# One gate for the special tokens, and squares moved ahead of the scaling in the input loop

## The chip, the cores and the metric

The kernel runs on the 8 cores of one Trainium2 chip, one launch, with the same program on every core and no exchange between them. Each core takes one half of the sequence of one of four batches. The metric is the device time of the slowest core in microseconds, and the median of the runs is compared.

## The reference, cut to what matters

```python
def reference(x, meta_tokens, norm_mix_g, w_in, ...):      # x (4, 4096, 1024), 16 meta tokens in front
    z = _rms_norm(h, norm_mix_g)
    p = z @ w_in                                            # 1024 -> 512 value | 512 gate | 512 ssm_u
    conv_out = silu(layer_norm(conv31(value * sigmoid(gate))))
    ssm_out = s5_mixer(ssm_u)                               # two directions, 64 states x 32 groups, then GLU
    h = h + concat(conv_out, ssm_out) @ w_out
    h = h + relu(_rms_norm(h) @ w_ff1) ** 2 @ w_ff2
    return _rms_norm(h)[:, 16:, :]
```

## The kernel before, in words

A core owns 2048 positions. For the state that comes in from the other side it also needs the 2048 positions of the far half, and 32 special positions (the meta tokens and the border rows). So its input is 33 tiles (`TILES`): tile 0 holds the 32 special rows, tiles 1 to 16 are the far half, tiles 17 to 32 its own. A tile is 128 rows of 1024 float32, 512 KB.

The program of each engine is written out by hand, and what orders one engine against another is semaphores: `at("name", key)` waits until the signal of that name and key, `so_far("name")` until all of that name that were signalled up to this place in the program. The stages are the input loop, the gates and the scan, the convolution, the SSM output, the GLU, the output projection and the feed-forward.

**The input loop** is where most of the change lies. For iteration n each engine has its part:

- SyncE (`sync_program`) loads tile n+4 into one of four buffers `XT` (`load`, L1535), once `z` of tile n has been written; in between it writes u chunks to memory (`u_write`), reads them back in another layout (`u_read`), and bounces the special rows (`special_bounce`), all on one queue in program order.
- ScalarE (`scalar_program`) does, in this order: `z_copy(n)` (L674, the transposed tile out of PSUM, odd tiles and those under 7), `scaled(n+1)` (L664, `z = x * rstd` into one of two buffers `ZT`), `square(n+2)` (L659, sum of squares into `ss`; the squares themselves are thrown away, into `ZT[n % 2]`, so that it waits for the transposes of tile n), `u_copy(n-6)` (L680), and by the tables `WB_AT` and `WINV_AT` some `wb_copy` (L687) and the scaling of one slice of `winv` (L753). `scaled(n+1)` needs `rstd(n+1)` of GpSimd.
- GpSimd (`gpsimd_program`) does one or two steps of the weight generator `weights()` (products of 128x1088 elements, L1380), by the table `W_AT`, and then `rstd(n+2)` (L1385 and a power on L1380), which needs `square(n+2)`. `W_AT` has no step at n = 25 and 26.
- TensorE (`tensor_program`) does `transposes(n)` (L283), which need `scaled(n)` and the copy of tile n-1 out of the one bank they use, `u_chunk(n-5)` (L306), and by its own `WB_AT` some `wb_rows(j)` (L323), eight transposes into one bank, so that `wb_rows(j)` waits for `wb_copy(j-1)`. At n = 23 to 26 there are two `v_far` each as well.
- VectorE copies the even tiles from 8 on, and makes the state tables.

After the loop TensorE does the last u chunks, three gates and `v_own`, whose results ScalarE and VectorE copy to `vo`. From the last such copy (L769) on, GpSimd runs a scan (`scan_local`, `scan_carry`, `scan_corr` over units 20 to 32) and then builds the convolution weights of quarter 4 (`cd_p`), for which `conv_pair(8)` waits. Meanwhile TensorE does the other gates: `gate_and_value(v)` makes gate and value of one chunk in two PSUM banks, `sigmoid(v)` on ScalarE and `gated(v)` on VectorE multiply them. Of the 20 entries of `VGC`, the entries 3 to 6 are the four channel quarters of the special rows, 32 columns each.

```python
            A.activation(ZT[n % 2][:nr, :], XT[n % 4][:nr, :], AF.Square, scale=1.0 / 32.0, accum_out=ss[n % 4][:nr, 0:1])
            A.activation(ZT[n % 2][:nr, :], XT[n % 4][:nr, :], AF.Identity, scale=ss[n % 4][:nr, 1:2])
        WB_AT = {8: (0, 1), 9: (2,), 10: (3,), 12: (4, 5), 13: (6,), 18: (7,), 19: (8,), 20: (9,), 21: (10,), 22: (11,), 23: (12, 13), 24: (14,)}
        W_AT = [2, 2, 2, 2, 2, 2, 1, 2, 1, 2, 1, 2, 1, 2, 1, 2, 1, 2, 1, 2, 2, 2, 1, 2, 1, 0, 0, 2, 1, 2, 1]
```

Of the kernel before, what the change touches and what calls it, by code (L numbers as in the profile page):

```python
# [7 lines left out]
BF16 = mybir.dt.bfloat16  # L8
# [3 lines left out]
D = 1024  # L12
# [38 lines left out]
def _emit(nc, known):  # L51
# [103 lines left out]
    ZT = [sb("zt%d" % i, [128, D], BF16, VV2 + 12288 + 2048 * i) for i in range(2)]  # L155
    zsl = sb("zsl", [128, 4, 8, 512], BF16, ZS)
# [51 lines left out]
    VGC = [("own", 0, 0), ("own", 1, 0), ("own", 2, 0)] + [("sp", 0, c) for c in range(4)] + \  # L208
          [("own", j % 4, j // 4) for j in range(3, 16)]
    VGB = [(1, 5)] * 3 + [(2, 3), (0, 1), (2, 3), (0, 1)] + [((0, 1), (2, 3))[j % 2] for j in range(13)]  # L210
# [6 lines left out]
    GB = [(4, 5, 2, 3), (0, 1, 6, 7)]  # L217
    STK = ["st0"] * 16 + ["st1"] * 4 + ["st2"] * 12
# [54 lines left out]
    def tensor_program(T):  # L273
# [96 lines left out]
        def gate_and_value(v):  # L370
            kind, b, c = VGC[v]
            n = 32 if kind == "sp" else 512
# [247 lines left out]
        for v in range(3, 20):  # L620
            gate_and_value(v)
# [31 lines left out]
    def scalar_program(A):  # L653
        def square(n):
            nr = nr_of(n)
            A.wait_ge(*at("xt_in%d" % (n % 4), n))
            if n >= 2:
                A.wait_ge(*at("zT_mm", n - 2))
            A.activation(ZT[n % 2][:nr, :], XT[n % 4][:nr, :], AF.Square, scale=1.0 / 32.0, accum_out=ss[n % 4][:nr, 0:1]).then_inc(*sig("sq", n))  # L659

        def scaled(n):
            nr = nr_of(n)
            A.wait_ge(*at("rstd", n))
            A.activation(ZT[n % 2][:nr, :], XT[n % 4][:nr, :], AF.Identity, scale=ss[n % 4][:nr, 1:2]).then_inc(*sig("z", n))  # L664

# [24 lines left out]
        def sigmoid(v):  # L690
            n = 32 if VGC[v][0] == "sp" else 512
# [1076 lines left out]
```

## Time and profile before

| | |
|---|---|
| median of 3 runs | 879.0 us (878.77 to 880.67) |
| the profiled execution | 880.37 us |
| span of its slowest core, core 4 | 879.1 us (the eight: 870.8 to 879.1) |
| between span and time | 1.3 us |
| TensorE busy | 767.5 us (87%) |
| VectorE, ScalarE, GpSimd busy | 493.1, 360.6 and 396.3 us |
| granted TensorE clock, mean | 0.972 |

The span of the slowest core and the 1.3 us around it make the time. TensorE is busy nearly throughout from about 210 us on; in the first 200 us no engine is, and the work passes from one to another. Start times below are microseconds from the start of the span of core 4.

### The profile page before, as it was taken

The page shows a single profiled execution, that of the slowest core. Times are in us where ns is not written, and L with a number is a line of the kernel's source. Part 1 is how long each engine was busy: PE and PEld are TensorE (multiplying, and loading weights), DVE is VectorE, ACT ScalarE, POOL GpSimd, SP SyncE. Part 2 cuts the span into 40 slices and gives each one's busy share as a digit, 9 for nine tenths or more (in the row PEclk, how much of TensorE's full clock was granted, in tenths as well). Part 3 has the DMA queues.
Part 4 walks back from the last instruction along what each step waited for, and adds up shares of the span by engine and source line. Part 5 has one row for each costly group of instructions (what it writes and reads, how often), then busy time and mean ns, then how long its engine had stood idle before and what let it go on. Part 6 is the DMA issues. An engine that isn't in the chain of part 4 may idle for free.

```text
span 879.1 us, 14794 instructions; the slowest of 8 cores (870.8 to 879.1 us)
## 1 busy us (share of the span) xinstructions
PE 767.5 (87%) x4643; PEld 384.4 (44%) x4712; DVE 493.1 (56%) x938; ACT 360.6 (41%) x592; POOL 396.3 (45%) x432
## 2 busy tenths in 40 slices
PE   0456667688988998799999999999999999999995
PEld 0323334345445585255544444444444444444442
DVE  4846875867888886456443534434243343433576
ACT  4978987633134548466611121111211112111553
POOL 3787894966899643000233333333323233232221
PEclk9988989999999999899999999999999999999998
DMA  8569986782239936892060603306033060230143
GB/s 234 164 185 219 195 162 134 142 107 48 77 87 99 132 96 181 215 257 70 1 97 0 97 1 45 52 1 97 0 42 56 1 96 1 37 61 1 72 168 145
DMA packets 62716, 85.15 MB, mean 97 GB/s; under 512 B 7824, under 2 KB 45840, under 8 KB 62640
## 3 DMA queue, kind: packets, MB, share of 16 engines
q1 hardware_dynamic: 46512, 60.93, 29.8%
q0 software_dynamic: 14544, 19.79, 15.4%
q10 hardware_dynamic: 1584, 3.48, 1.1%
q8 instruction: 40, 0.66, 0.3%
q14 instruction: 36, 0.29, 0.1%
HBM read 85.56 MB, written 18.40 MB: 118 GB/s over the span
## 4 chain that ended last, share of the span: by engine, by line
PE 68%; POOL 11%; issue 8%; ACT 7%; SPq 2%; DVE 2%; DMA 1%; ACTq 0%; POOLq 0%; DVEq 0%
PE p_pb L557 25%; PE p_pb L570 25%; PE p_pb L530 6%; SPq L1587 2%; ACT s_zt L659 2%; PE p_pb L306 2%; PE p_pb L476 2%; POOL s_ct L1380 2%; POOL s_cw L1380 1%; ACT s_wb L687 1%; ACT s_zt L664 1%; PE p_pb L385 1%; PE p_pb L427 1%; POOL s_pst L1305 1%; PE p_pb L437 1%
## 5 line engine op out<-in xcount | busy, mean ns | idle before, releaser
L875 DVE TENSOR_TENSOR s_h<-s_h,p_pb 128x512 f32<-128x512 f32 x280 | 189.8, 686 | 255.0 <-PE p_pb L570 245.2
L1380 POOL TENSOR_TENSOR s_hid<-s_rl 128x512 bf16<-128x512 f32 x128 | 132.3, 1038 | 320.7 <-ACT s_rl L843 320.7
L557 PE MATMUL p_pb<-s_zf,s_w1c 128*128 128x512 bf16 x1002 | 224.9, 379 | 1.2
L570 PE MATMUL p_pb<-s_w2c,s_hid 128*128 128x512 bf16 x1005 | 225.0, 379 | 1.0
L843 ACT ACTIVATE s_rl<-p_pb 128x512 f32<-128x512 f32 x128 | 75.9, 596 | 317.3 <-PE p_pb L557 308.0
L570 PEld LDWEIGHTS p_pb<-s_w2c,s_hid 128*128 128x128 bf16 x1024 | 100.2, 98 | 120.9 <-issue 0.6
L557 PEld LDWEIGHTS p_pb<-s_zf,s_w1c 128*128 128x128 bf16 x1024 | 100.0, 98 | 120.2
L306 PE MATMUL p_pb<-s_zsl,s_winu 128*128 128x512 bf16 x243 | 67.9, 426 | 13.0 <-ACT s_ust L680 10.8
L385 PE MATMUL p_pb<-s_zsl,s_winv 128*128 128x512 bf16 x250 | 55.9, 379 | 5.6 <-DVE s_usc L1083 3.9
L283 PE MATMUL p_pb<-s_ident,s_zt 128*128 128x128 bf16 (+1 forms) x264 | 24.0, 244 | 40.5 <-ACT s_zt L664 39.9
L664 ACT ACTIVATE s_zt<-s_xt,s_ss 128x1024 bf16<-128x1024 f32 (+1 forms) x33 | 38.0, 1153 | 21.2 <-POOL s_ss L1380 21.2
L306 PEld LDWEIGHTS p_pb<-s_zsl,s_winu 128*128 128x128 bf16 x256 | 25.9, 107 | 43.7 <-issue 25.4
L385 PEld LDWEIGHTS p_pb<-s_zsl,s_winv 128*128 128x128 bf16 x256 | 24.6, 98 | 36.2 <-issue 7.7
L283 PEld LDWEIGHTS p_pb<-s_ident,s_zt 128*128 128x128 bf16 (+1 forms) x264 | 18.9, 111 | 48.6 <-issue 48.1
L1380 POOL TENSOR_TENSOR s_cw<-s_ct,s_ct 128x1088 bf16<-128x1088 f32 x16 | 39.9, 2495 | 0.6
L530 PE MATMUL p_pb<-s_wout,s_mixc 128*128 128x512 bf16 x124 | 33.7, 389 | 6.5 <-DMA s_mixc<-scr_yc 6.3
L1380 POOL TENSOR_TENSOR s_ct<-s_pwre,s_cmat 128x1088 f32<-128x1088 f32 x16 | 34.3, 2147 | 2.9 <-ACT s_winu L741 1.5
L659 ACT ACTIVATE s_zt<-s_xt 128x1024 bf16<-128x1024 f32 (+1 forms) x33 | 34.6, 1048 | 1.9 <-PE p_pb L283 1.2
L1380 POOL TENSOR_TENSOR s_ct<-s_pwim,s_cmat 128x1088 f32<-128x1088 f32 x16 | 34.3, 2146 | 0.0
L530 PE MATMUL p_pb<-s_wout,s_mixs 128*128 128x512 bf16 x125 | 33.5, 389 | 0.2
L875 DVE TENSOR_TENSOR s_zf<-p_pb,s_pv 128x1024 bf16<-128x1024 bf16 x16 | 19.6, 1225 | 24.9 <-PE p_pb L539 24.9
L875 DVE TENSOR_TENSOR s_wsr<-p_pb,s_wt 128x512 bf16<-128x512 f32 x32 | 20.7, 681 | 15.2 <-PE p_pb L323 15.2
(201 smaller groups left out, 954.9 us busy)
## 6 DMA issues: line engine op xcount, KB each, us to landing
s_xt<-xl SPq DMA_DIRECT2D x32, 512.0 KB, 7.3
s_h<-xl SPq DMA_DIRECT2D x16, 512.0 KB, 14.2
s_w1c<-w_ff POOLq DMA_DIRECT2D x8, 1024.0 KB, 11.9
s_w2c<-w_ff POOLq DMA_DIRECT2D x8, 1024.0 KB, 11.3
out<-s_h SPq DMA_DIRECT2D x15, 512.0 KB, 2.6
s_wstv<-w_in SPq DMA_DIRECT2D x4, 1024.0 KB, 8.7
s_kf<-scr_rs SPq DMA_DIRECT2D x8, 384.0 KB, 18.9
s_wstu<-w_in SPq DMA_DIRECT2D x4, 512.0 KB, 12.2
```

The costliest lines, as they stand in the source:

```text
L283: i = T.transpose(pbv[:, k * 128:k * 128 + nr], ZT[n % 2][:nr, k * 128:(k + 1) * 128], ident[:nr, :nr])
L306: mm = T.matmul(pb[i % 2][:], winu[:, k, c * 128:(c + 1) * 128], zrhs(kind, b, k), start=(k == 0), stop=(k == 7))
L385: mm = T.matmul(pb[VGB[v][half]][:, 0:n], winv[:, k, (1 - half) * 512 + c * 128:(1 - half) * 512 + (c + 1) * 128], zrhs(kind, b, k), start ...
L476: mm = T.matmul(byj[:, m], cw[64 * gi:64 * gi + 64, u, ri, e0:e0 + 8, :], st[64 * gi:64 * gi + 64, u, ri, :], start=False, stop=n == 8 and ...
L530: mm = T.matmul(pb[OPB[t % 3][half]][:, :], src[:, k % 4, t * 128:(t + 1) * 128], wout[:, k, half * 512:(half + 1) * 512], start=(k == 4), ...
L557: mm = T.matmul(pb[f][:, :], w1c[fc % 2][:, k, f * 128:(f + 1) * 128], zf[:, k, b * 512:(b + 1) * 512], start=(k == 0), stop=(k == 7))
L570: mm = T.matmul(pb[4 + n % 4][:, :], hid[step % 2][:, f, ti * 128:(ti + 1) * 128], w2c[fc % 2][:, f, half * 512:(half + 1) * 512], start=f ...
L659: A.activation(ZT[n % 2][:nr, :], XT[n % 4][:nr, :], AF.Square, scale=1.0 / 32.0, accum_out=ss[n % 4][:nr, 0:1]).then_inc(*sig("sq", n))
L664: A.activation(ZT[n % 2][:nr, :], XT[n % 4][:nr, :], AF.Identity, scale=ss[n % 4][:nr, 1:2]).then_inc(*sig("z", n))
L843: A.activation(rl[f % 2][:], pb[f][:, :], AF.Relu).then_inc(*sig("relu", (step, f)))
L875: return V.tensor_tensor(o, a, b, op=op)
L1380: return G.tensor_tensor(o, a, b, op=op)
```

## The change

Four parts, all before 260 us of the span.

1. For tiles 6 to 22 (`SQ_OWN`) `square(n+2)` stands at the head of iteration n, and `z_copy(n)` and `scaled(n+1)` at its end, behind `u_copy`, `wb_copy` and the slice of `winv`. The squares go to a buffer of their own, `sqt`, in space that the loaded `wstu` leaves and that `vf` takes later, so the wait for the transposes is gone, and one for `winu` and for the square before is there. The first `far_copy` of VectorE waits for square 22.
2. For the other tiles `square(n+2)` and `scaled(n+1)` change places.
3. `scaled(n)` waits for the transposes of tile n-2 itself, since the square no longer does it.
4. The special rows' four entries of `VGC` become one: gate and value of the four quarters, 64 matmuls of 32 columns, then one sigmoid of 128 columns and one product. The own chunks take the entries 4 to 16.

```diff
+    sqt = sb("sqt", [128, D], BF16, VV1 + 8704)
...
-    VGC = [("own", 0, 0), ("own", 1, 0), ("own", 2, 0)] + [("sp", 0, c) for c in range(4)] + \
+    VGC = [("own", 0, 0), ("own", 1, 0), ("own", 2, 0)] + [("sp", 0, 0)] + \
           [("own", j % 4, j // 4) for j in range(3, 16)]
-    VGB = [(1, 5)] * 3 + [(2, 3), (0, 1), (2, 3), (0, 1)] + [((0, 1), (2, 3))[j % 2] for j in range(13)]
+    VGB = [(1, 5)] * 3 + [(2, 3)] + [((0, 1), (2, 3))[j % 2] for j in range(13)]
...
+    SQ_OWN = range(6, 23)
...
-                was = {1: 0, 2: 1, 4: 2, 5: 3, 6: 4, 7: 6, 8: 5}.get(v, v - 2)
+                was = {1: 0, 2: 1, 4: 2}.get(v, v - 2)
...
+            cs = [(cc, slice(32 * cc, 32 * cc + 32)) for cc in range(4)] if kind == "sp" else [(c, slice(0, 512))]
             for half in range(2):
-                for k in range(8):
-                    mm = T.matmul(pb[VGB[v][half]][:, 0:n], winv[:, k, (1 - half) * 512 + c * 128:(1 - half) * 512 + (c + 1) * 128], zrhs(kind, b, k),
-                                  start=(k == 0), stop=(k == 7))
+                for cc, cols in cs:
+                    for k in range(8):
+                        mm = T.matmul(pb[VGB[v][half]][:, cols], winv[:, k, (1 - half) * 512 + cc * 128:(1 - half) * 512 + (cc + 1) * 128], zrhs(kind, b, k),
+                                      start=(k == 0), stop=(k == 7))
...
         def square(n):
             nr = nr_of(n)
             A.wait_ge(*at("xt_in%d" % (n % 4), n))
-            if n >= 2:
+            if n >= 2 and n not in SQ_OWN:
                 A.wait_ge(*at("zT_mm", n - 2))
-            A.activation(ZT[n % 2][:nr, :], XT[n % 4][:nr, :], AF.Square, scale=1.0 / 32.0, accum_out=ss[n % 4][:nr, 0:1]).then_inc(*sig("sq", n))
+            if n in SQ_OWN:
+                A.wait_ge(*so_far("winu"))
+                A.wait_ge(*so_far("sq"))
+            junk = sqt if n in SQ_OWN else ZT[n % 2]
+            A.activation(junk[:nr, :], XT[n % 4][:nr, :], AF.Square, scale=1.0 / 32.0, accum_out=ss[n % 4][:nr, 0:1]).then_inc(*sig("sq", n))
 
         def scaled(n):
             nr = nr_of(n)
             A.wait_ge(*at("rstd", n))
+            if n >= 2:
+                A.wait_ge(*at("zT_mm", n - 2))
...
         for n in range(NT):
-            z_copy(n)
-            if n + 1 < NT:
-                scaled(n + 1)
-            if n + 2 < NT:
+            if n + 2 in SQ_OWN:
                 square(n + 2)
+            else:
+                z_copy(n)
+                if n + 2 < NT:
+                    square(n + 2)
+                if n + 1 < NT:
+                    scaled(n + 1)
...
+            if n + 2 in SQ_OWN:
+                z_copy(n)
+                scaled(n + 1)
...
             if i == 0:
                 V.wait_ge(*at("cw", 8))
+                V.wait_ge(*at("sq", 22))
```

ScalarE in iterations 12 and 13 of the input loop before (`s_xt1` is the buffer of tile 13, `s_xt2` that of 14, `s_xt3` that of 15; `s_zt` the scaled tile, `s_ss` the sums, `p_pb4` the bank of the transposes):

```order
L664 ACTIVATE s_zt1_112<-s_xt1_108,s_ss1_56 128x1024
L659 ACTIVATE s_zt0_111,s_ss2_57<-s_xt2_109 128x1024
L680 CAST s_ust2_122<-p_pb0 128x512
L687 COPY s_wb1_92<-p_pb6 128x4x2x128 x2
L753 ACTIVATE s_winv_116<-s_wstv1_119,s_pv_44 128x1024
L674 COPY s_zsl_113<-p_pb4 128x8x128
L664 ACTIVATE s_zt0_111<-s_xt2_109,s_ss2_57 128x1024
L659 ACTIVATE s_zt1_112,s_ss3_58<-s_xt3_110 128x1024
L680 CAST s_ust3_123<-p_pb1 128x512
L687 COPY s_wb1_92<-p_pb6 128x4x2x128
```

and the same two iterations in the change (L666 is the square, L673 the scaling, L683 the copy of the transposes, L689, L696 and L765 the three others):

```order
L666 ACTIVATE s_sqt_113,s_ss2_57<-s_xt2_109 128x1024
L689 CAST s_ust2_123<-p_pb0 128x512
L696 COPY s_wb1_92<-p_pb6 128x4x2x128 x2
L765 ACTIVATE s_winv_117<-s_wstv1_120,s_pv_44 128x1024
L673 ACTIVATE s_zt1_112<-s_xt1_108,s_ss1_56 128x1024
L666 ACTIVATE s_sqt_113,s_ss3_58<-s_xt3_110 128x1024
L689 CAST s_ust3_124<-p_pb1 128x512
L696 COPY s_wb1_92<-p_pb6 128x4x2x128
L683 COPY s_zsl_114<-p_pb4 128x8x128
L673 ACTIVATE s_zt0_111<-s_xt2_109,s_ss2_57 128x1024
```

Between the scaling of tile 13 and that of 14 stood the square of 14; now the square of 15 stands there, and the copies of u and wb and the slice of winv are those of one iteration later.

TensorE from the end of `v_own`, with what the first matmul of each piece waits for, before:

```order
L385 MATMUL p_pb<-s_zsp,s_winv 128x32 [waits vo_a]
L385 MATMUL p_pb<-s_zsp,s_winv 128x32 x15
L385 MATMUL p_pb<-s_zsp,s_winv 128x32 [waits sg,vgx]
L385 MATMUL p_pb<-s_zsp,s_winv 128x32 x15
L385 MATMUL p_pb<-s_zsp,s_winv 128x32 [waits sg,vgx]
L385 MATMUL p_pb<-s_zsp,s_winv 128x32 x15
L385 MATMUL p_pb<-s_zsp,s_winv 128x32 [waits sg,vgx]
L385 MATMUL p_pb<-s_zsp,s_winv 128x32 x15
L385 MATMUL p_pb<-s_zsl,s_winv 128x512 [waits sg,vgx]
L385 MATMUL p_pb<-s_zsl,s_winv 128x512 x15
```

and in the change:

```order
L388 MATMUL p_pb<-s_zsp,s_winv 128x32 [waits vo_a]
L388 MATMUL p_pb<-s_zsp,s_winv 128x32 x63
L388 MATMUL p_pb<-s_zsl,s_winv 128x512 [waits sg,vgx]
L388 MATMUL p_pb<-s_zsl,s_winv 128x512 x15
```

The 64 small matmuls are the same, without the three waits between them; ScalarE and VectorE have three instructions fewer each.

## Rows read from the trace of the kernel before

**Rows 1.** The page's chain of work that ended last, shares by engine

```profile
PE 68%; POOL 11%; issue 8%; ACT 7%; SPq 2%; DVE 2%; DMA 1%; ACTq 0%; POOLq 0%; DVEq 0%
```

**Rows 2.** Busy time by stretch: PE, PEld, DVE, ACT, POOL, clock, DMA share, GB/s

```profile
46.20:126.80 80.60, 49.33 (x340) 27.33 (x347) 54.19 (x122) 67.72 (x91) 68.38 (x58) 0.87 0.85 198
170.00:204.00 34.00, 29.40 (x368) 17.21 (x368) 23.30 (x57) 15.10 (x35) 20.37 (x10) 1.00 0.65 93
```

**Rows 3.** ScalarE's waits from 46.2 to 126.8 us: total us, times, longest

```profile
ACT s_zt L664 <- POOL s_ss L1380: 9.2, 6, 2.9
ACT s_zsl L674 <- PE p_pb L283: 2.7, 3, 1.3
ACT s_wb L687 <- PE p_pb L323: 2.1, 2, 1.2
```

**Rows 4.** GpSimd's waits for the squares, 35 to 134 us, then 134 to 152 us

```profile
POOL s_ss L1385 <- ACT s_zt L659: 8.7, 9, 3.2
...
POOL s_ss L1385 <- ACT s_zt L659: 11.7, 3, 6.6
```

**Rows 5.** ScalarE in order of time, iterations 12 and 13: start, us, idle before

```profile
76.51 1.15 ACT L664 ACTIVATE s_zt<-s_xt,s_ss 128x1024 bf16<-128x1024 f32 x1 [0.94 <-POOL s_ss L1380]
77.57 1.04 ACT L659 ACTIVATE s_zt<-s_xt 128x1024 bf16<-128x1024 f32 x1
...
78.61 0.56 ACT L680 CAST s_ust<-p_pb 128x512 bf16<-128x512 f32 x1
79.07 1.01 ACT L687 COPY s_wb<-p_pb 128x1024 bf16<-128x1024 bf16 x1
81.33 1.01 ACT L687 COPY s_wb<-p_pb 128x1024 bf16<-128x1024 bf16 x1 [1.25 <-PE p_pb L323]
...
84.50 1.01 ACT L674 COPY s_zsl<-p_pb 128x1024 bf16<-128x1024 bf16 x1 [1.11 <-PE p_pb L283]
85.41 1.15 ACT L664 ACTIVATE s_zt<-s_xt,s_ss 128x1024 bf16<-128x1024 f32 x1
```

**Rows 6.** TensorE in order of time: wb rows, a tile's transposes, one u chunk

```profile
72.00 0.61 PE L323 MATMUL p_pb<-s_ident,s_wsr 128*128 128x128 bf16 x8
73.26 0.61 PE L283 MATMUL p_pb<-s_ident,s_zt 128*128 128x128 bf16 x8 [0.65 <-ACT s_zt L664]
74.67 1.89 PE L306 MATMUL p_pb<-s_zsl,s_winu 128*128 128x512 bf16 x8 [0.80 <-ACT s_ust L680]
```

**Rows 7.** ScalarE's scaling of tile 7, and SyncE's issue of loads 9 and 10

```profile
46.26 1.15 ACT L664 ACTIVATE s_zt<-s_xt,s_ss 128x1024 bf16<-128x1024 f32 x1 [2.55 <-POOL s_ss L1380]
...
44.95 0.85 SPq L1535 DMA_DIRECT2D s_xt<-xl  x2
```

**Rows 8.** Issue to landing of L1535: all loads, the two at 45, that at 71.2

```profile
DMA to landing us min/median/max: 3.9/7.3/12.9
...
DMA to landing us min/median/max: 5.2/5.6/6.0
...
DMA to landing us min/median/max: 12.1/12.1/12.1
```

**Rows 9.** Iterations 26 and 27: ScalarE's scaling of tile 27, GpSimd's rstd of tile 28

```profile
149.03 1.15 ACT L664 ACTIVATE s_zt<-s_xt,s_ss 128x1024 bf16<-128x1024 f32 x1 [0.71 <-POOL s_ss L1380]
...
151.37 0.22 POOL L1385 TENSOR_SCALAR s_ss<-s_ss 128x1 f32<-128x1 f32 x1 [2.44 <-ACT s_zt L659]
```

**Rows 10.** End of v_own: ScalarE's last copies, and GpSimd before its scan

```profile
201.41 3.41 ACT L769 COPY s_vo<-p_pb 128x256 f32<-128x256 f32 x12 [0.85 <-PE p_pb L365]
...
204.26 0.54 POOL L1476 DMA_DIRECT2D s_cwx<-cwx  x1 [12.55 <-PE p_pb L365]
205.10 0.83 POOL L1305 TENSOR_TENSOR s_pst<-s_vo,s_pxre 128x384 f32<-128x384 f32 x1 [0.29 <-ACT s_vo L769]
```

**Rows 11.** The special gates on VectorE and TensorE, and conv_pair(8)

```profile
L1079 DVE TENSOR_TENSOR s_stsp<-p_pb,s_sgt x4: 294/295/300, 205.1 to 206.8; 128x32 bf16<-128x32 f32 x4
...
207.50 13.76 PE L385 MATMUL p_pb<-s_zsl,s_winv 128*128 128x512 bf16 x62 [0.91 <-DVE s_stsp L1079]
...
284.31 1.26 PE L427 MATMUL p_pb<-s_uc,s_cd 128*128 128x256 bf16 x10 [1.37 <-POOL s_cd L1380]
```

More of the change, by code:

```diff
@@ L371, in gate_and_value @@
             kind, b, c = VGC[v]
-            n = 32 if kind == "sp" else 512
             if v == 0:
@@ L391, in strip_set @@
                 T.wait_ge(*at("cw", 15))
-                T.wait_ge(*at("vgx", 18))
+                T.wait_ge(*at("vgx", 15))
             elif p4 == 1:
-                T.wait_ge(*at("vgx", 19))
+                T.wait_ge(*at("vgx", 16))
             else:
@@ L619, in tensor_program @@
             v_own(i)
-        for v in range(3, 20):
+        for v in range(3, 17):
             gate_and_value(v)
@@ L690, in sigmoid @@
         def sigmoid(v):
-            n = 32 if VGC[v][0] == "sp" else 512
+            n = 128 if VGC[v][0] == "sp" else 512
             A.wait_ge(*at("vg_gate", v))
@@ L769, in scalar_program @@
                 A.copy(vo[:, 2 * i + x].rearrange("p r (j b) -> p r j b", j=8), src).then_inc(*sig("vo_a", (i, x)))
-        for v in range(3, 20):
+        for v in range(3, 17):
             sigmoid(v)
@@ L1076, in gated @@
             if kind == "sp":
-                if c == 0:
-                    V.wait_ge(*at("ssp_w", "u"))
-                V.tensor_tensor(stsp[:, :, c, :].rearrange("p s k -> p k s"), pb[vb][:, 0:32].rearrange("p (k s) -> p k s", k=4),
-                                sgt_of(v)[:, 0:32].rearrange("p (k s) -> p k s", k=4), op=ALU.mult).then_inc(*sig("vgx", v))
+                V.wait_ge(*at("ssp_w", "u"))
+                V.tensor_tensor(stsp[:].rearrange("p s c k -> p c k s"), pb[vb][:, 0:128].rearrange("p (c k s) -> p c k s", c=4, k=4),
+                                sgt_of(v)[:, 0:128].rearrange("p (c k s) -> p c k s", c=4, k=4), op=ALU.mult).then_inc(*sig("vgx", v))
                 return
@@ L1163, in vector_program @@
         V.tensor_copy(mask_ps, maskf[:]).then_inc(*sig("scan_tab"))
-        for v in range(3, 7):
+        for v in range(3, 4):
             gated(v)
@@ L1175, in vector_program @@
         sc = scan()
-        for v in range(7, 20):
+        for v in range(4, 17):
             advance(sc, 6)
@@ L1628, in sync_program @@
         c_write(2)
-        S.wait_ge(*at("vgx", 6))
+        S.wait_ge(*at("vgx", 3))
         S.wait_ge(*at("spec_u", 1))
         special_bounce("c")
-        for v in range(7, 20):
+        for v in range(4, 17):
             c_write(v)
```

## The prediction

> **What bounds the kernel now.** I read the spans of the cores first (core 4, the slowest, 879.1 us), then the chain that ended last, then busy time by stretch, and then the waits of ScalarE and GpSimd in the input loop. The chain gives TensorE 68% of the span, GpSimd 11% and ScalarE 7% [rows 1]. TensorE's part is the feed-forward and everything after the convolution, where the change has no hand. ScalarE's part is the input loop; GpSimd's is the loop and, above all, its scan, which begins with the last copy of `v_own` at 205.1 us, having waited 12.55 us for it [rows 10], and holds the path until `conv_pair(8)` at 284.31 us, which waits 1.37 us for GpSimd's weights [rows 11]. So each microsecond by which `v_own` ends earlier should come off the whole, and the question is what the input loop gains.
>
> In the middle of the loop (46.2 to 126.8 us, from the scaling of tile 7 to that of tile 23) ScalarE is busy 67.7 of 80.6 us and GpSimd 68.4 [rows 2]: two nearly full engines that wait for each other. ScalarE waits 9.2 us for `rstd`, 2.7 for transposes and 2.1 for wb rows [rows 3], 14.0 in all. GpSimd waits 8.7 us for squares from 35 to 134 us, and 11.7 us in three waits between 134 and 152 [rows 4], where its table gives it no weight step and `v_far` is in the loop. The reader should see why both wait: a square is made only one iteration before its `rstd` is due, and GpSimd puts one or two products of over 2 us in front of it. Where GpSimd has two, ScalarE waits; where ScalarE has two wb copies and a slice of winv, GpSimd waits.
>
> **Part 1, the squares ahead.** ScalarE's work stays the same, instruction for instruction. What changes is that the square after `scaled(n+1)` is that of tile n+3, not n+2, so `rstd` has one iteration more. In the stretch of rows 2 neither engine's full load reaches 80.6 us, so with this slack ScalarE's waits for `rstd` go nearly whole: 9.2 us. The 4.8 us of waits for TensorE change form, and the new order adds waits. Its new waits, one by one:
>
> - wb copies ahead of the scaling. At n = 8, 12 and 19 a `wb_copy` needs rows that TensorE makes only after the transposes and the u chunk of the same iteration: 0.61 + 1.89 + 0.61 us and some 0.3 us of handing over, 3.4 us after the scaling ends [rows 6]. ScalarE is there after a square (1.04), a u copy (0.46) and at n = 8 and 12 a first wb copy (0.90) [rows 5]: 2.4 us, or 1.5 at n = 19. That leaves waits of 1.0, 1.0 and 1.9 us; I add 0.8 at n = 8, where matmuls run at the lower clock more often. 4.7 us, and now `scaled` and so TensorE's next transposes stand behind each. Before, the second wb copy at n = 12 cost 1.25 us and the copy behind it 1.11 [rows 5].
> - Load 9. SyncE issues it at 44.95 us behind the bounce of the special rows [rows 7], and it lands 5.6 us later [rows 8], at 50.5. The bounce starts with a copy that now stands ahead of a tile's copy and a scaling, so I take 1.5 us off: 49.0. ScalarE wants this tile after the scaling of tile 7, at 47.4 [rows 7]: a wait of 1.6 us, between 0 and 3.1.
> - The other loads. A load still starts when its buffer's tile is scaled, but its square is wanted two iterations later, not three: about 9.5 us after the scaling ends at the new pace, against 15 before. The median landing of 7.3 us still fits, and the one of 12.1 us does not [rows 8]. At its place, where the iterations are long (8.9 us between the scalings of tiles 13 and 14 [rows 5]), I count 1.3 us.
> - Leaving the moved order at n = 21 and 22, ScalarE waits for transposes behind a wb row: 2.1 us, of the size of two of the waits in rows 5.
>
> Together 9.7 us in place of 14.0: **4.3 us gained** by the scaling of tile 23. The bounds: at best ScalarE waits so little that GpSimd is full, and its 8.7 us of waiting [rows 4] are the gain; at worst load 9 costs 3.1, the three wb waits 2.3 each and the late load 2.5, 14.6 us in all with the 2.1, and 0.6 us is lost.
>
> The Trainium skill, "DMA: Bandwidth & Descriptors", Rules for kernel authors, says to issue a transfer early and to wait for it late. This part does the opposite for 17 tiles; held to that rule alone, the gain would be what the slow case below gives.
>
> **Parts 2 and 3, square before scaling elsewhere.** At n = 0 to 3 the order costs TensorE a tile by 1.05 us, but GpSimd's first product waits for `winu`, and ScalarE's work up to that is the same sum: nothing. From n = 23 on, a square comes 1.05 us earlier and the scaling as much later. The scaling of tile 27 waited 0.71 us for `rstd`, and `rstd` of tile 28 waited 2.44 us for its square [rows 9]; from there GpSimd has no wait in the loop. I take 1.4 us: the 2.44 less the 1.05 by which the scaling is later, which delays `v_far` and a product that waits for it. Bounds: 0 and 2.4. The added waits inside `scaled` are for transposes of two tiles before, done by then: nothing.
>
> **Does it arrive?** After the last scaling TensorE is busy 29.4 of 34 us up to `v_own`'s end [rows 2], so this stretch is as long as before and only moves. GpSimd finishes its products before and waited 12.55 us there [rows 10]; it moves along. From 205 us the scan, the convolution and all behind it follow in a chain of waits. I pass the gain on in full.
>
> **Part 4, one gate.** Three waits between the small matmuls and the one of 0.91 us behind them go, with three products of 0.295 us on VectorE [rows 11]: about 1.5 us for TensorE. It then waits longer for GpSimd at 284.31, where it has 1.37 us to spare already: counted at nothing. Were GpSimd not late there, it would be worth up to 1.5 us. At worst nothing is lost, since no instruction is added.
>
> **Sum.** 4.3 + 1.4 = 5.7 us. The profiled execution took 880.37 us, so 874.7; it is 1.4 above the median of the runs shown, 879.0, and against that the forecast is **873.3 us**.
>
> **The rivals.**
>
> *GpSimd becomes the bound.* Loads land in time and the wb waits fall where ScalarE has slack anyway. The gain is GpSimd's 8.7 us and the 2.44 us [rows 4, 9], 11.1: **867.9 us**. For it speaks that GpSimd is a little fuller than ScalarE, 68.4 us against 67.7 [rows 2]; against, that ScalarE's waits now stand in one serial order with TensorE's work.
>
> *Waits exchanged.* The worst case above, a loss of 0.6, with nothing from part 2: **879.6 us**, and with a part of either, 877 to 880. For it speaks that iteration 12 already has as much waiting for TensorE as for GpSimd [rows 5].
>
> *Loads late, the slow side.* The mechanism is the buffer of the tile: its load starts when it is scaled, lands, then comes the square at the head of the queue, behind it u and wb copies and the next scaling, which frees the next buffer. That loop covers three tiles and takes the landing and some 4.5 us (scaling 1.15, issue and handing over 0.4, square 1.04, u copy 0.46, and 1.4 for the mean of wb, winv and tile copies) [rows 5]. Three tiles took 3 x 80.6 / 16 = 15.1 us before, so it loses from a mean landing of 10.6 us on. At 11.6 us it costs a third of a microsecond in each of 16 tiles, 5.3 us, less the 1.4 of part 2: +3.9, **882.9 us**. For it speaks the DMA engines' share of 0.85 over the stretch [rows 2] and landings up to 12.9 us [rows 8]; against it the median of 7.3. This is also where the skill's rule above leads.
>
> That the change does not do what it says is no case of its own: the order of instructions shows the squares one tile ahead.
>
> **Chances.** A measurement of this kernel tells a difference from none at about 0.2%, 1.8 us. My forecast 0.58, GpSimd the bound 0.14, waits exchanged 0.18, loads late 0.10. Faster by over 0.2% holds the first nearly whole, the second, and a third of the exchange: 0.77. The same: most of the exchange, 0.12. Slower: late loads and a little, 0.11. The range leaves out late loads (0.10) and half of the second case (0.07): 868 to 880.5.
>
> **What would show it.** ScalarE's waits for `rstd` between the scalings of tiles 7 and 23 fall from 9.2 us to under 2, GpSimd's for squares before 134 us from 8.7 to under 4. New are a wait of the square for its load, at most 4 us in all and first at tile 9, and longer waits for wb rows at n = 8, 12 and 19. The scaling of tile 23 comes near 122.5 instead of 126.86, the start of GpSimd's scan near 199.5 instead of 205.1, and all stretches behind are as long as they were. The special gates take one piece of TensorE and the next gate follows without a wait, while `conv_pair(8)` waits some 2.9 us. Wrong would be: many waits of squares for loads with landings near 10 us; ScalarE idle for TensorE as long as it was for GpSimd; or a scan that starts earlier while the convolution does not.

## The result and the profile after

The changed kernel takes 877.1 us (median of 20 runs), the kernel before on the same chip 879.9 (20 runs): ratio **0.9968, 95% interval 0.9958 to 0.9979**, 2.8 us faster. The forecast was 5.7 us. Two of the changed kernel's 20 runs (925.9 and 982.7 us) fell in a slow state, in which four cores show a lower granted clock, and the ratios here and below leave such runs out. In a later comparison on another chip (e12) the same kernel gave 0.9939 (0.9922 to 0.9956). The two intervals do not overlap, so all that can be said of the gain is 0.3 to 0.6%, and small differences below are only read between kernels that ran on one chip.

The profiled execution took 875.58 us. The spans of its eight cores, which lay within 8.3 us before, now lie within 12.7:

```profile
core 0: 867.6 us, clock 0.979
core 1: 863.3 us, clock 0.978
core 2: 874.3 us, clock 0.969
core 3: 867.9 us, clock 0.981
core 4: 871.3 us, clock 0.977
core 5: 864.6 us, clock 0.979
core 6: 861.6 us, clock 0.980
core 7: 872.2 us, clock 0.975
```

The other runs look the same: over the 18 the spans lie 12.6 us apart on average, against 7.3 to 8.8 for the kernel before, by chip. So one core can't stand for the kernel. I read the slowest, core 2, and the fastest, core 6, both from the scaling of tile 7 to that of tile 23. Busy time there (PE, PEld, DVE, ACT, POOL, clock, DMA share, GB/s), core 2 and then core 6, against [rows 2]:

```profile
45.62:130.47 84.85, 52.66 (x348) 28.79 (x349) 53.13 (x123) 67.06 (x91) 70.86 (x58) 0.84 0.77 194
```
```profile
45.41:119.96 74.55, 48.84 (x342) 26.80 (x349) 54.44 (x123) 66.84 (x91) 70.76 (x58) 0.90 0.79 209
```

The work is the same on both, the idle time of ScalarE is 17.8 us on one and 7.7 on the other. Its groups with their waits (busy us, mean ns | idle before), core 2, answering to [rows 3]:

```profile
L673 ACT ACTIVATE s_zt<-s_xt,s_ss 128x1024 bf16<-128x1024 f32 x17 | 19.7, 1158 | 1.8 <-POOL s_ss L1395 1.8
L666 ACT ACTIVATE s_sqt<-s_xt 128x1024 bf16<-128x1024 f32 x14 | 14.8, 1060 | 8.5 <-DMA s_xt<-xl 8.4
L696 ACT COPY s_wb<-p_pb 128x1024 bf16<-128x1024 bf16 x11 | 11.3, 1024 | 6.2 <-PE p_pb L325 6.2
...
L683 ACT COPY s_zsl<-p_pb 128x1024 bf16<-128x1024 bf16 x8 | 8.1, 1014 | 0.9 <-PE p_pb L285 0.9
...
L666 ACT ACTIVATE s_zt<-s_xt 128x1024 bf16<-128x1024 f32 x2 | 2.1, 1058 | 2.1 <-PE p_pb L285 2.1
```

and core 6:

```profile
L673 ACT ACTIVATE s_zt<-s_xt,s_ss 128x1024 bf16<-128x1024 f32 x17 | 19.7, 1160 | 1.2 <-POOL s_ss L1395 1.2
L666 ACT ACTIVATE s_sqt<-s_xt 128x1024 bf16<-128x1024 f32 x14 | 14.8, 1060 | 1.1 <-DMA s_xt<-xl 1.1
L696 ACT COPY s_wb<-p_pb 128x1024 bf16<-128x1024 bf16 x11 | 11.3, 1024 | 3.4 <-PE p_pb L325 3.4
```

Both waits for `rstd` (1.8 and 1.2) are that of the scaling of tile 7, ahead of the stretch; within it ScalarE waits for GpSimd no more. What differs is the loads. The read-out here is that a load's wait does not come alone. Core 2, ScalarE in order of time:

```profile
45.62 1.15 ACT L673 ACTIVATE s_zt<-s_xt,s_ss 128x1024 bf16<-128x1024 f32 x1 [1.84 <-POOL s_ss L1395]
52.48 1.06 ACT L666 ACTIVATE s_sqt<-s_xt 128x1024 bf16<-128x1024 f32 x1 [5.72 <-DMA s_xt<-xl]
...
57.46 1.03 ACT L696 COPY s_wb<-p_pb 128x1024 bf16<-128x1024 bf16 x1
61.68 1.01 ACT L696 COPY s_wb<-p_pb 128x1024 bf16<-128x1024 bf16 x1 [3.19 <-PE p_pb L325]
```

The square of tile 9 stands at the head of the queue and waits 5.72 us. The scaling of tile 8, copies and all else wait behind it, so TensorE is idle too. Then, TensorE on core 2 (against [rows 6]):

```profile
56.31 1.01 PE L285 MATMUL p_pb<-s_ident,s_zt 128*128 128x128 bf16 x8 [5.12 <-ACT s_zt L673]
57.12 3.62 PE L308 MATMUL p_pb<-s_zsl,s_winu 128*128 128x512 bf16 x8
60.53 1.06 PE L325 MATMUL p_pb<-s_ident,s_wsr 128*128 128x128 bf16 x8
```

after 5.12 us without work, and at the lower level of the clock, 0.50 of full speed:

```profile
56.00:60.00 4.00, 3.69 (x15) 1.87 (x16) 2.57 (x5) 2.49 (x5) 3.44 (x4) 0.50 0.95 337
```

The same three on core 6, with a clock of 1.00 from 50 to 54 us:

```profile
50.28 0.61 PE L285 MATMUL p_pb<-s_ident,s_zt 128*128 128x128 bf16 x8 [0.69 <-ACT s_zt L673]
50.94 1.67 PE L308 MATMUL p_pb<-s_zsl,s_winu 128*128 128x512 bf16 x7
52.59 0.61 PE L325 MATMUL p_pb<-s_ident,s_wsr 128*128 128x128 bf16 x8
```

So the second wb copy of n = 8 waits 3.19 us on core 2 and 0.84 on core 6. The other cores bear this out: it waits 2.2 to 3.2 us on the five on which the square of tile 9 waits 2.7 us or more, and 0.8 on the three others. Why the load is late is seen on SyncE's queue, core 2 and then core 6 (start, us):

```profile
36.11 0.33 SPq L1575 DMA_DIRECT2D ssp_u<-s_stsp  x1
40.81 4.70 SPq L1579 DMA_DIRECT2D s_usp<-ssp_u  x8
45.60 0.85 SPq L1550 DMA_DIRECT2D s_xt<-xl  x2
```
```profile
35.92 0.33 SPq L1575 DMA_DIRECT2D ssp_u<-s_stsp  x1
37.88 3.66 SPq L1579 DMA_DIRECT2D s_usp<-ssp_u  x8
41.64 0.86 SPq L1550 DMA_DIRECT2D s_xt<-xl  x2
```

The write of the special rows' bounce lands about 2 us after its issue on one core and 4.6 on the other, its read-back waits for it, and loads 9 and 10 are issued behind the read-back: at 41.6 us or at 45.6. Of these 4.0 us the later landing of the write makes 2.7 and the eight issues of the read-back 1.0 (4.70 us against 3.66). Load 9 then also takes longer to land, on core 2 and then core 6:

```profile
DMA to landing us min/median/max: 6.7/6.7/6.7
```
```profile
DMA to landing us min/median/max: 4.4/4.4/4.4
```

In the kernel before there was no such spread to be seen: the same write landed 1.5 to 2.5 us after its issue on all eight cores, and load 9 was issued at 43.8 to 45.6 us. In the changed kernel the write is issued 1.5 us earlier (35.8 to 37.0 us in place of 37.4 to 38.5), and it lands in 1.9 to 2.1 us on three cores and in 4.1 to 4.8 on five. On these five the load of tile 8, which was issued some 4 us ahead of it on the same queue, is slow too: 5.0 to 6.5 us to its landing, against 3.5 to 3.8. Why these five, no run shows.

**Where the time of the slowest core went.** Four lengths, worked out per core from the starts of the last scaling, of the first matmul of the output projection and of the feed-forward, and the span:

| | last scaling | to the output projection | to the feed-forward | to the end |
|---|---|---|---|---|
| before, core 4 (slowest) | 169.5 | 187.3 | 70.2 | 452.2 |
| after, core 2 (slowest) | 171.9 | 187.9 | 62.4 | 452.2 |
| before, mean of 8 | 169.1 | 186.6 | 67.5 | 452.2 |
| after, mean of 8 | 165.5 | 186.8 | 63.4 | 452.2 |

Nothing but the input loop and the output projection changes by more than 0.6 us. On the mean core the loop ends 3.6 us earlier; on the slowest core of after it ends later than it did before, and that execution is faster only because its output projection is not among the long ones.

### The profile page after: what moved, and what is told of

It is laid out like the page before. It is cut to its first block, busy times and chain, and to the rows that moved or that the text cites. A ratio compares the mean times of both kernels' runs of the same rounds, so it can differ in the third digit from the quotient of the medians.

```text
span 874.3 us, 14888 instructions; the slowest of 8 cores (861.6 to 874.3 us)
## 1 busy us (share of the span) xinstructions
PE 771.1 (88%) x4712; PEld 384.9 (44%) x4712; DVE 491.7 (56%) x935; ACT 360.8 (41%) x589; POOL 396.7 (45%) x432
## 4 chain that ended last, share of the span: by engine, by line
PE 66%; POOL 9%; ACT 8%; issue 7%; DMA 5%; DVE 3%; SPq 2%; ACTq 0%; POOLq 0%; DVEq 0%
PE p_pb L573 25%; PE p_pb L560 25%; PE p_pb L533 6%; DMA s_xt<-xl 3%; PE p_pb L308 2%; ACT s_zt L673 2%; POOL s_yv L1515 1%; PE p_pb L388 1%; PE p_pb L430 1%; POOL s_pst L1320 1%; PE p_pb L440 1%; PE p_pb L441 1%; PE p_pb L285 1%; POOL s_vo L1383 1%; PE p_pb L542 1%
## 5 line engine op out<-in xcount | busy, mean ns | idle before, releaser
L308 PE MATMUL p_pb<-s_zsl,s_winu 128*128 128x512 bf16 x256 | 70.9, 429 | 1.2 <-DVE s_zsl L1156 1.2
L285 PEld LDWEIGHTS p_pb<-s_ident,s_zt 128*128 128x128 bf16 (+1 forms) x264 | 18.9, 112 | 75.0 <-issue 74.5
L673 ACT ACTIVATE s_zt<-s_xt,s_ss 128x1024 bf16<-128x1024 f32 (+1 forms) x33 | 37.9, 1149 | 5.0 <-POOL s_ss L1395 5.0
L708 ACT ACTIVATE s_sgt<-p_pb 128x512 f32<-128x512 f32 (+1 forms) x16 | 9.2, 577 | 43.8 <-PE p_pb L388 43.8
```

The lines of the kernel that those rows point to most:

```text
L285: i = T.transpose(pbv[:, k * 128:k * 128 + nr], ZT[n % 2][:nr, k * 128:(k + 1) * 128], ident[:nr, :nr])
L308: mm = T.matmul(pb[i % 2][:], winu[:, k, c * 128:(c + 1) * 128], zrhs(kind, b, k), start=(k == 0), stop=(k == 7))
L708: A.activation(sgt_of(v)[:, 0:n], pb[VGB[v][0]][:, 0:n], AF.Sigmoid).then_inc(*sig("sg", v))
```

## The experiments

Ratios are to the kernel before on the same chip. "7 to 23" is the time between the scalings of these tiles, mean of the eight cores and range, from one profile each; "last" is the start of the last scaling, mean and latest; "projection" is the third length of the table above.

| kernel | ratio (95%) | 7 to 23 | last | projection |
|---|---|---|---|---|
| before | | 81.3 (80.6 to 81.6) | 169.1, 170.5 | 67.5 |
| changed | 0.9968 (0.9958 to 0.9979) | 79.0 (74.5 to 84.8) | 165.5, 171.9 | 63.4 |
| e1 squares only | 0.9968 (0.9950 to 0.9986) | 79.6 (74.0 to 87.7) | 167.1, 174.4 | 63.9 |
| e2 gate only | 0.9984 (0.9974 to 0.9994) | 81.6 (81.0 to 82.1) | 169.8, 172.0 | 65.7 |
| e3 read-back moved | 0.9943 (0.9926 to 0.9961) | 77.3 (74.0 to 80.0) | 164.4, 166.9 | 64.2 |
| e4 the same, in before | 1.0001 (0.9991 to 1.0012) | 81.5 (81.4 to 81.7) | 169.4, 169.8 | 67.1 |
| e5 e3 and h loads later | 0.9945 (0.9931 to 0.9959) | 76.7 (75.3 to 78.0) | 163.5, 165.1 | 66.1 |
| e6 h loads later, in before | 1.0005 (0.9996 to 1.0014) | 81.5 (81.0 to 82.1) | 169.6, 170.8 | 65.9 |
| e7 e3 and wb spread | 0.9898 (0.9882 to 0.9914) | 73.8 (72.0 to 76.7) | 160.4, 165.0 | 65.5 |
| e8 old order from n = 21 | 0.9971 (0.9959 to 0.9983) | 77.1 (72.5 to 81.3) | 166.2, 169.4 | 65.8 |
| e9 e10 and wb spread | 0.9880 (0.9867 to 0.9894) | 73.1 (71.8 to 74.5) | 159.5, 161.7 | 65.1 |
| e10 both late loads mended | 0.9924 (0.9908 to 0.9941) | 76.7 (74.4 to 78.7) | 163.2, 166.2 | 64.4 |
| e11 wb spread | 0.9891 (0.9874 to 0.9908) | 75.0 (72.4 to 77.3) | 161.9, 166.3 | 65.1 |
| e12 changed, again | 0.9939 (0.9922 to 0.9956) | 78.7 (75.2 to 83.1) | 165.4, 169.0 | 63.1 |
| e13 half tiles | 0.9928 (0.9913 to 0.9943) | 77.7 (75.3 to 80.7) | 163.7, 166.3 | 64.1 |
| e14 half tiles, in before | 0.9996 (0.9987 to 1.0005) | 81.6 (81.2 to 82.1) | 169.5, 170.6 | 65.4 |
| e15 half tiles, wb spread | 0.9871 (0.9853 to 0.9888) | 73.4 (72.3 to 75.8) | 160.2, 163.2 | 64.0 |

One chip each: e1 to e4, e5 to e8, e9 to e12, e13 to e15. The theories were T1 (late loads at the head of ScalarE's queue spread the cores, and the slowest sets the time), T2 (the gain is lost behind the loop), T3 (the wb copies, now ahead of the scaling, take it), T4 (the new order from n = 21 on costs) and T5 (the gate costs or gains something). T2 is out by the table of lengths: from the last scaling to the output projection the mean core takes 186.8 us after and 186.6 before. The kernels e13 to e15 leave out half of the rows of the tiles from 9 on, so they compute something else and serve as probes only.

**e1 and e2, the change in two.** e1 keeps the four entries of `VGC`, e2 keeps only the one gate:

```diff
e1 -    VGC = [("own", 0, 0), ("own", 1, 0), ("own", 2, 0)] + [("sp", 0, 0)] + \
e1 +    VGC = [("own", 0, 0), ("own", 1, 0), ("own", 2, 0)] + [("sp", 0, c) for c in range(4)] + \
```

> ScalarE's new order without the single gate (the special tokens keep their four quarters). Both theories of the loop (T1: the squares gain on every core but one core pays a late load; T2: the gain is lost behind the loop) price the gate at 0: then this is the changed kernel again, ratio 0.997 of the kernel before. If the gate costs something at conv_pair(8) (T5), this is faster than the changed kernel: each us of it 0.1%. If the gate is what gained, the ratio is 1.000.

> The kernel before with the single gate and nothing else. By the term of the prediction 0 us, ratio 1.000 (within 0.2%). Under T5 it is off by what the gate costs or gives; together with the squares alone it must add up to the measured 0.997.

The squares alone give the whole ratio of the change. Their profile holds the longest late load of the study: on core 5 the square of tile 15 waits 7.6 us and the stretch takes 87.7. The gate alone gives 0.9984, a gain of 1.4 us where I had 0; its profile shows nothing of it in the loop, and on the squares it adds nothing that shows, so where those 1.4 us lie is not settled.

**e3 and e4, the read-back of the special rows moved** in both kernels.

```diff
                 special_bounce("u")
+            if n == 16:
+                special_read("u")
```

> The changed kernel with SyncE's read-back of the special tokens' u rows moved from just behind its write (input iteration 4) to iteration 16, so that the loads of tiles 9 and 10 are not issued behind a wait for that write. T1: the square of tile 9 no longer waits 5.7 us on the slowest core; both loads are issued near 38 us instead of 45.6, the waits of squares for loads in 46 to 124 us are under 3 us on every core, the last scaling of the slow cores is 3 to 5 us earlier, and the ratio against the kernel before goes from 0.997 to about 0.993. T2 (lost behind the loop) and T3 (lost in the copies of the weights' transposes): no change, 0.997.

> The same move of SyncE's read-back in the kernel before, as the control. There the square of tile 9 comes behind the scaling of tile 8 and its load has landed by then: T1 expects 0 (ratio 1.000 within 0.2%). If the read-back costs the kernel before as much as the changed one, this gains 0.3 to 0.5% as well, and the load's wait is no cost of the change.

The square of tile 9 waits for nothing on any core, and the latest last scaling comes at 166.9 us. But the square of tile 15 waits 3.6 to 6.1 us on four cores, where it waited up to 2.7 in the changed kernel's profile (and up to 7.6 in e1's); the expectation was under 3 us of such waits in all. The ratio is 0.9943 against e1's 0.9968 on the same chip, with overlapping intervals: not told apart from no change by the time alone. The control is flat, as T1 has it. In the kernel before, a late load of tile 9 is hidden: on core 0, the latest, it is followed by a shorter wait for `rstd`, 1.13 us where core 4 has 2.90, and 1.66 + 1.13 is 2.8 again.

```profile
51.59 1.06 ACT L659 ACTIVATE s_zt<-s_xt 128x1024 bf16<-128x1024 f32 x1 [1.66 <-DMA s_xt<-xl]
...
54.34 1.15 ACT L664 ACTIVATE s_zt<-s_xt,s_ss 128x1024 bf16<-128x1024 f32 x1 [1.13 <-POOL s_ss L1380]
```

**e5 and e6, SyncE's first two loads of h behind the reads of channel blocks 2 and 3.**

```diff
-        for t in range(2):
-            h_load(t)
         for c in (2, 3):
             S.wait_ge(*at("ycw%d" % c, 0))
             back_read("yc", c, c + 1, 0, 8, mixc)
-        for t in range(2, 16):
+        for t in range(16):
             h_load(t)
```

> The changed kernel with the read-back moved as in e3, and with SyncE's first two loads of h (1 MB) put behind the reads of the convolution's channel blocks 2 and 3 instead of ahead of them. From the first matmul of the output projection to that of the feed-forward the cores so far took 61.5 to 70 us, and the long ones wait up to 6.4 us for these reads, with the clock at its lower level around the wait. T1b (the slowest core is the one that is late in the loop or waits there; both spread the cores, and the mean core gains about 6 us): this stage is 61 to 64 us on all cores, the eight spans lie within 8 us, and the ratio goes from 0.994 to about 0.990. T2b (the stage is long because of the memory's load, whatever the order of the queue): no change against e3, 0.994.

> The kernel before with only the two loads of h moved. T1b: its cores show the same wait (0 to 6.4 us; the stage took 62.9 to 70.3 us), so its slowest core gains 4 to 7 us too: ratio 0.992 to 0.995, eight spans within 5 us. The change in the input loop is then worth, on kernels without this wait, the difference between this and e5. T2b: 1.000.

A miss: no gain in either kernel, and the projection still takes up to 69.7 us. TensorE from 345 to 385 us, core 7 of the changed kernel:

```profile
L533 PE MATMUL p_pb<-s_wout,s_mixc 128*128 128x512 bf16 x56 | 15.0, 389 | 3.8 <-DMA s_mixc<-scr_yc 3.8
L515 PE MATMUL p_pb<-s_mixs,s_gluw 128*128 128x512 bf16 x40 | 8.8, 379 | 0.0
L542 PE MATMUL p_pb<-s_ident,s_zt 128*128 128x128 bf16 x40 | 3.0, 219 | 0.0
```

and core 2 of e5:

```profile
L533 PE MATMUL p_pb<-s_wout,s_mixc 128*128 128x512 bf16 x50 | 15.0, 419 | 2.4 <-DMA s_mixc<-scr_yc 2.3
L515 PE MATMUL p_pb<-s_mixs,s_gluw 128*128 128x512 bf16 x29 | 6.6, 379 | 0.1
L542 PE MATMUL p_pb<-s_ident,s_zt 128*128 128x128 bf16 x32 | 2.4, 219 | 2.0 <-ACT s_zt L851 2.0
```

The waits of these matmuls for the read did shrink, from 33 us over the eight cores of before to 7 in e6, but the stage did not follow. In this trace a part of the wait only moved, to the transposes behind the residual sums, which need h.

**e7 and e11, wb copies spread**, so that none waits for rows that TensorE makes in the same iteration; e7 with e3's edit, e11 without.

```diff
-        WB_AT = {8: (0, 1), 9: (2,), 10: (3,), 12: (4, 5), 13: (6,), 18: (7,), 19: (8,), ...
+        WB_AT = {8: (0,), 9: (1,), 10: (2,), 11: (3,), 12: (4,), 13: (5,), 14: (6,), 18: (7,), 19: (8,), ...
```

(ScalarE's table; TensorE's has the same spreading, one iteration ahead up to n = 13.)

> As e3, with the copies of the weights' transposes on ScalarE spread so that none waits for rows that TensorE makes in the same iteration. T3 (the wb copies, now ahead of the scaling, took a part of the gain: 4.2 to 8 us of waits on ScalarE by core): those waits fall under 2 us, the last scaling comes 2 to 4 us earlier than in e3 (160.6 to 166.9 us by core), ratio 0.990 to 0.992. If GpSimd is the bound by now: the waits go to rstd instead, and the ratio stays at 0.994.

> The changed kernel with the wb copies spread as in e7 and SyncE's queue untouched. If wb waits and late loads are two separate costs that add up (split alone 0.994 to 0.995, split and wb 0.990), this gives 0.992 to 0.993, and the square of tile 9 still waits 2.7 to 5.7 us on some cores. If the wb copies' spreading only pays where the loads are in time, 0.996.

T3 holds. ScalarE in e11, core 2, from the scaling of tile 7 to that of 23:

```profile
L666 ACT ACTIVATE s_sqt<-s_xt 128x1024 bf16<-128x1024 f32 x14 | 15.1, 1077 | 7.0 <-DMA s_xt<-xl 7.0
L696 ACT COPY s_wb<-p_pb 128x1024 bf16<-128x1024 bf16 x11 | 11.5, 1048 | 0.0
```

The wb waits are gone on all eight cores (4.7 us on the mean core of e12), the mean from tile 7 to 23 is 3.7 us shorter than in e12 (78.7 to 75.0), and the ratio is 0.9891 against 0.9939, intervals apart. The waits for loads did not just stay, they grew from 4.0 to 5.6 us on the mean core and took a part of the gain back. e7 against e5 (0.9898 and 0.9945) and e9 against e10 (0.9880 and 0.9924) repeat the result, each pair on one chip with intervals apart. It is the largest part that any of the experiments found, larger than I expected of e11 (0.992 to 0.993).

**e8, the order of before from n = 21 on.**

```diff
-                if n + 2 < NT:
+                if n < 21 and n + 2 < NT:
                     square(n + 2)
                 if n + 1 < NT:
                     scaled(n + 1)
+                if n >= 21 and n + 2 < NT:
+                    square(n + 2)
```

> The changed kernel with the order before (scaling of tile n+1, then square of tile n+2) from n = 21 on, where the moved squares waited 5.0 to 5.8 us for transposes. If part 2 gains (1.4 us by the prediction) this is slower than the changed kernel, 0.998 to 0.999; if those waits are a loss (T4), it is faster, 0.994; if a wait only changes its name, the same, 0.997.

The scaling of tile 23 comes earlier and the rest takes 43.4 us on the mean core instead of 40.7. The last scaling is at 166.2 us against 165.5, 165.4 and 167.1 in the three profiles with the new order, and the ratio, 0.9971, lies near the changed kernel's 0.9968, though this was another chip and on a third it gave 0.9939. Part 2 is worth nothing that shows; a wait changed its name.

**e9 and e10, the load of tile 15 mended too**: the first read of far u from n = 10 to 12, two small tables from n = 12 to 17.

```diff
-            if n >= 10 and (n - 10) % 4 == 0:
+            if n in (12, 14) or n >= 18 and (n - 10) % 4 == 0:
```

> As e7, and SyncE's first read of far u (512 KB) and two small tables moved from iterations 10 and 12 to 12 and 17, behind the loads of tiles 15 and 16. T1 (what spreads the cores in the loop is a square at the head of ScalarE's queue whose load is late; in e7 that of tile 15, issued at 68.1 us behind this read, waited 5.5 to 6.8 us on the slow cores and 0.2 to 0.9 on the fast ones): this wait falls under 2 us, scalings of tiles 7 to 23 take 72 to 74 us on all cores (e7: 72.0 to 76.7), ratio 0.987 against 0.990. If the 1 MB of weights loaded just ahead of it is what delays it, the wait stays above 4 us and so does the ratio.

> The changed kernel with both late loads of SyncE's queue mended (the read-back of e3 and the read of far u of e9) and the wb copies as the change has them. T1: 74 to 76 us from the scaling of tile 7 to that of 23 on all cores (e3: 74.0 to 80.0; the changed kernel 74.5 to 84.8), ratio 0.991. If the ratio stays at 0.994, the loads' waits only covered waits for TensorE behind them.

The squares of tiles 9 and 15 wait on no core, the range of the stretch falls from 7.9 us (e12) to 4.3 (e10) and, with the wb copies, to 2.7 (e9). In time e10 is 0.9924 against 0.9939 of e12 and e9 0.9880 against 0.9891 of e11: the mended loads are worth some 0.1 to 0.2%, not separated from nothing. On the mean core e10 is 2.0 us shorter from tile 7 to 23 than e12, but its projection is 1.3 us longer. Nor are the late loads gone: the wait has moved to tile 19, whose load stands behind the second read of far u and is issued at 85.2 us on core 6 and at 89.3 on core 0. It is up to 3.6 us in e10 and 3.9 in e9, on most cores, where e12 had at most 1.6. Core 0 of e10:

```profile
96.84 1.06 ACT L666 ACTIVATE s_sqt<-s_xt 128x1024 bf16<-128x1024 f32 x1 [3.56 <-DMA s_xt<-xl]
```

On the mean core of e10 the squares still wait 2.8 us for loads, against 4.0 in e12, so no kernel here shows what the change would give without them. The stretch was expected at 74 to 76 us on all cores for e10 and came at 74.4 to 78.7. e9 is the fastest kernel of the study that computes everything, 869.5 us.

> The changed kernel itself, on the same chip as the three above. Every theory expects 0.997 (0.996 to 0.998) again; its cores give a second set of profiles: from the scaling of tile 7 to that of 23 between 74 and 85 us by core, longest where the square of tile 9 waits for its load.

The ratio, 0.9939, lies outside the 0.996 to 0.998 that was expected. The input loop is not what differs: on the mean core the last scaling comes at 165.4 us, as it did (165.5). The waits are where they were, on other cores: the square of tile 9 waits 5.3, 3.1, 3.1, 3.1 and 2.1 us on cores 1, 2, 4, 6 and 0.

**e13, e14 and e15, tiles from 9 on loaded by half.**

```diff
-                S.dma_start(out=xt[:], in_=_rows(xl, (260 if kind == "far" else 2) + 128 * hf, s))
+                rows = slice(0, 64) if n >= 9 else slice(0, 128)
+                S.dma_start(out=xt[rows, :], in_=_rows(xl, (260 if kind == "far" else 2) + 128 * hf, s)[rows])
```

> The changed kernel with only rows 0 to 63 of each tile from 9 on loaded (256 KB instead of 512 KB; the other rows keep the numbers of an earlier tile, so what is computed from them isn't the reference's). T1 (late loads, one core of each pair losing the memory to the other, take a part of the gain): no square waits for its load, the scalings of tiles 7 to 23 take 74 to 76 us on all eight cores (74.5 to 84.8 in the changed kernel), the last scaling lies within 3 us over the cores, ratio to the whole kernel before 0.990 to 0.992. T3b (the waits are only covered by others): the spread stays over 6 us, and the ratio at 0.994 to 0.997.

> The same halving in the kernel before (again rows 64 to 127 from tile 9 on are not loaded, and the result there is not the reference's), as the control. Its loop hardly waits for loads (0 to 1.7 us by core): 81.3 us between the scalings of tiles 7 and 23 as before, ratio 1.000, at best 0.998. If its time falls as much as e13's, the loads are no cost that came with the change.

> As e11 (the wb copies spread), with the tiles' loads halved as in e13 (rows 64 to 127 not loaded from tile 9 on). If the two costs add up: 71 to 73 us between the scalings of tiles 7 and 23 on all cores, ratio 0.985 to 0.988. There GpSimd must be nearly full: its waits for squares in this stretch under 3 us. If GpSimd already is the bound with the loads in time, no more than e13 by 1 us.

The control is flat, but neither theory's numbers came. The ratio of e13 is 0.9928. The square of tile 9 still waits 2.5 to 3.2 us on five cores, and the range is 5.4 us. Half the bytes help little: load 9 lands in 3.4 to 4.0 us instead of 3.9 to 6.0 in e12, but it is issued as late as before. Core 6 of e13:

```profile
36.28 0.33 SPq L1576 DMA_DIRECT2D ssp_u<-s_stsp  x1
41.42 4.62 SPq L1580 DMA_DIRECT2D s_usp<-ssp_u  x8
46.14 1.18 SPq L1551 DMA_DIRECT2D s_xt<-xl  x2
```

e15 adds the wb copies' gain again. On four of its cores the stretch takes 72.3 us; GpSimd waits for no square in it on these four, and ScalarE waits for `rstd` again within it (1.4 us on core 2, 2.1 on core 6). That is the floor that GpSimd sets, some 9 us under before.

## Why the prediction was off

The direction was right, and so was the mechanism of the gain: ScalarE no longer waits for `rstd`. The size was not, 5.7 us against 2.8. What failed is the term for the loads, 2.9 us, and the step from one core to the slowest. The ratio of e12 would make the gain 5.4 us, close to the forecast, but by luck: on its mean core the loop gives 3.7 us of the 5.7, and the projection, which the forecast had as unchanged, gives 4.4. By its steps:

- **Waits for `rstd` go**: right. None is left between the scalings of tiles 7 and 23 on any core, and core 6 shows what follows: 74.55 us, with no wait of GpSimd for squares. But GpSimd's waits for squares before 134 us, which were to fall under 4, are 4.0 to 10.7 us by core. And the account of before was too large: 9.2 us holds the 2.55 ahead of the scaling of tile 7 [rows 7] and lacks the 1.44 ahead of tile 23's. The stretch has 12.9 us of idle time (80.6 less 67.7 [rows 2]), not 14.0: 1.1 us too much gain.
- **wb copies, 4.7 us**: well sized. 3.4 and 6.2 us on cores 6 and 2, 4.5 on the mean one, and taking them away gave 3.7 us.
- **Transposes, 2.1 us**: a little more, 3.2 on the mean core, as the copies of the tiles wait for them too.
- **The loads, 1.6 + 1.3 us: the step that failed.** Core 2 has 8.4 us, core 6 1.1, the mean core 4.3; tile 9's alone is 5.7 on core 2, beyond its bound of 3.1, and it brings 2.4 us more at the next wb copy, where TensorE runs at the lower clock. With both, core 2 takes 4.2 us longer for the stretch than the 80.6 of before, where the worst case had a loss of 0.6. I had let the issue of load 9 come 1.5 us earlier because the bounce starts earlier. The bounce did start 1.5 us earlier, but on five cores its write landed 4.1 to 4.8 us after its issue in place of 1.5 to 2.5, and load 9 went out at 44.8 to 46.9 us, no earlier than before. (The 5.6 us to its landing was the median of two loads; tile 9's own took 5.2.)
- **From one core to the slowest**: also failed. On the mean core 7 to 23 gained 2.3 us and the loop 3.6; forecast were 4.3 and 5.7. Before, the stretch took the same 80.6 to 81.6 us on every core, so the one I read could stand for all. After, the eight spread over 10.3 us: ScalarE has no wait for `rstd` left there that would hide a late load. The forecast had no term for this. In e12's comparison, with the spans of all runs on record, the mean core gained 6.9 us and the slowest 4.9.
- **How far this is shown**: the sizes of the waits and their spread are read from traces. That the late loads cost the kernel time was tested by e3 and e10, and there the whole time did not move clear of the noise; only the part of the wb copies did.
- **Parts 2 and 3, 1.4 us**: from the scaling of tile 23 on 1.6 us are gained (42.3 to 40.7), but e8 shows that the same time is paid just before: net nothing that shows.
- **The gate, 0**: the small matmuls run in one piece and the next gate follows without a wait, as forecast. `conv_pair(8)` waits 1.64 us, not 2.9 (1.37 [rows 11]), and no run says why. Alone the gate gave 0.16%.
- **Passed on in full**: right from the scan to the output projection, 151.5 to 152.7 us against 151.4 to 151.7 before; the scan starts at 195.5 to 207.1 us by core, 200.5 on the mean one, with 199.5 forecast. "All stretches behind are as long as they were" is wrong: the projection is 4.2 us shorter on the mean core, by chance in the forecast's favour.

"Loads late, the slow side" named this resource, but as a cycle that every tile pays at a mean landing of 10.6 us. What came is single loads, those of tiles 9 and 15 above all, that are late by their place in SyncE's queue. The Trainium skill, "DMA: Bandwidth & Descriptors", Rules for kernel authors, asks to issue early and wait late; core 2's 5.72 us and e3, which issued this load early and took the wait away, agree with it. As a price for the whole change it was too harsh. The exchange of waits comes nearest to core 2, though it is worse than its price, and the bound of GpSimd to core 6.

## What to carry to other kernels

Before an operation moves to the head of an in-order queue, look at each of its inputs: a transfer issued behind another's completion carries that one's spread. The traces of before do not show this spread, on any core, so give such an input a wide bound, and read all cores afterwards. An idle stretch that opens in such a place costs twice if TensorE comes out of it at the lower clock (5.7 us here, and 2.4 at the next copy). And spread small copies so that none waits for a product of its own iteration: here that was worth nearly as much again as the reordering itself, 0.5% and 0.6% on one chip (e11 and e12).

## What was not expected

- Late loads differ between neighbours. Summed waits of squares for loads in the changed kernel, from tile 7 on: cores 0 and 1 5.0 and 1.3 us, 2 and 3 8.9 and 5.9, 4 and 5 7.4 and 1.7, 6 and 7 1.7 and 5.8; in e12 4.2 and 8.3, 4.5 and 1.7, 5.8 and 2.0, 5.2 and 1.8. In most pairs one core has most of it, but not in all (2 and 3). The Trainium skill, "HBM Reference", Specifications (TRN2), says that two cores share the bandwidth of one memory domain. The pattern of most pairs (7.4 and 1.7 us) fits this, but no run here separates a pair, and halving the tiles' bytes did not remove it.
- The projection takes 61.5 to 70.3 us by core, for equal work. The long ones wait up to 6.3 us for the read of the convolution's result. Its mean fell from 67.5 to 63.4 us with the change, without any edit there, a larger gain than that of the loop. But it varies between profiles: with the loop of before it is 65.4 to 67.5, with the moved squares 63.1 to 66.1. The cores of a pair reach it 5.1 to 7.9 us apart in the changed kernel and 0.8 to 2.0 before, which may be why; e7 and e8, also far apart (3.8 to 9.0), have 65.5 and 65.8. This stays open.
